# Opening an output projection with half-contractions whose operands were split during attention

**Profiler page.** How to read it: one execution, slowest core, us unless ns; L and a number is a source line. 1 busy time by engine, 2 the same in 40 slices (tenths; PEclk the granted TensorE clock), 3 DMA queues, 4 the chain that set the end, 5 groups by cost and what they waited for, 6 DMA issues and landing times. The chain is left out here.

```text
span 4614.0 us, 57747 instructions
## 1 busy us (share of the span) xinstructions
PE 4031.0 (87%) x19861; PEld 3102.9 (67%) x19861; DVE 2615.2 (57%) x3176; ACT 1869.3 (41%) x2596; POOL 726.8 (16%) x770
## 2 busy tenths in 40 slices
PE   3999997569979999987879999856997999999693
PEld 2788884359956666656758888725996666666473
DVE  5543003457778888874255500045676888888532
ACT  3221111235547777761132211112453777777310
POOL 0011101478510000000000110035863000000000
PEclk9999997789989999998989999967998999999896
DMA  6111113744520000017231111265455000000635
GB/s 238 62 69 68 55 69 128 172 115 135 150 76 21 23 23 23 23 47 206 105 127 69 55 68 69 76 182 136 122 148 129 24 23 23 22 23 16 166 135 205
DMA packets 319745, 418.01 MB, mean 91 GB/s; under 512 B 104336, under 2 KB 254212, under 8 KB 292428
## 3 DMA queue, kind: packets, MB, share of 16 engines
q1 hardware_dynamic: 315232, 386.57, 26.9%
q10 hardware_dynamic: 4352, 29.36, 2.4%
HBM read 267.95 MB, written 147.91 MB: 90 GB/s over the span
## 5 line engine op out<-in xcount | busy, mean ns | idle before, releaser
L1687 DVE TENSOR_REDUCE att_sb_part<-att_banks 128x1 f32<-128x512 f32 x992 | 658.8, 685 | 150.7 <-PE att_banks L1572 142.6
L1675 ACT ACTIVATE att_sb_probs<-att_banks 128x1024 f32<-128x1024 f32 x512 | 524.9, 1025 | 379.3 <-PE att_banks L1598 379.1
L1705 DVE TENSOR_TENSOR att_sb_p_lo<-att_sb_probs,att_sb_p_hi 128x1024 fp32r<-128x1024 f32 x512 | 623.6, 1218 | 22.6 <-ACT att_sb_p_hi L1679 20.5
L1679 ACT ACTIVATE att_sb_p_hi<-att_sb_probs 128x1024 fp32r<-128x1024 f32 x512 | 543.3, 1061 | 16.2
L254 PE MATMUL proj_banks<-proj_sb_h_hi,proj_sb_w_hi 128*128 128x512 f32 x1600 | 518.3, 405 | 6.2 <-DVE proj_sb_w_lo L376 6.2
L254 PE MATMUL proj_banks<-proj_sb_h_lo,proj_sb_w_hi 128*128 128x512 f32 x1600 | 515.6, 403 | 0.0
L254 PE MATMUL proj_banks<-proj_sb_h_hi,proj_sb_w_lo 128*128 128x512 f32 x1600 | 515.5, 403 | 0.0
L376 DVE TENSOR_TENSOR proj_sb_w_lo<-proj_sb_w_raw,proj_sb_w_hi 128x1024 fp32r<-128x1024 f32 x52 | 69.2, 1330 | 640.8 <-ACT proj_sb_w_hi L312 640.8
L996 PE MATMUL dn_banks<-dn_sb_room 128*128 128x128 f32 x3072 | 379.8, 283 | 59.6 <-DMA dn_sb_room<-proj 28.3
L996 PEld LDWEIGHTS dn_banks<-dn_sb_room 128*128 128x128 f32 x3072 | 367.8, 198 | 82.2 <-DMA dn_sb_room<-proj 38.5
L1614 PE MATMUL att_banks<-att_sb_p_hi,att_sb_v_hi 128*65 128x512 f32 x1024 | 406.7, 397 | 12.7 <-DVE att_sb_o L1711 11.3
(11 more groups left out here) (225 smaller groups left out, 5748.9 us busy)
## 6 DMA issues: line engine op xcount, KB each, us to landing
proj<-proj_sb_out SPq DMA_DIRECT2D x52, 1024.0 KB, 4.4
dn_sb_kq<-proj SPq DMA_DIRECT2D x64, 512.0 KB, 5.3
proj_sb_w_raw<-in_w_in SPq DMA_DIRECT2D x52, 516.0 KB, 5.2
dn_sb_room<-proj SPq DMA_DIRECT2D x32, 768.0 KB, 5.2
att_sb_q<-att_q SPq DMA_DIRECT2D x64, 256.0 KB, 2.9
out_sb_x<-x_res SPq DMA_DIRECT2D x16, 1024.0 KB, 7.0
x_res<-out_sb_x SPq DMA_DIRECT2D x16, 1024.0 KB, 4.1
out_sb_w_raw<-in_w_out SPq DMA_DIRECT2D x24, 512.0 KB, 4.9
```

What stands on the lines that cost most here:

```text
L1675: nc.scalar.activation(probs[:, pair % 2], ps[:, 2 * (pair % 2):2 * (pair % 2) + 2, :], ACT.Exp, scale=SCALE).then_inc(s["exp_done"], 1)
L1679: nc.scalar.activation(p_hi[:, pair % SLOTS], probs[:, pair % 2], ACT.Copy).then_inc(s["hi_done"], 1)
L1687: nc.vector.tensor_reduce(part[:, w // NQ, w % NQ:w % NQ + 1], ps[:, 4 + w % 2, :], AX.X, ALU.max) \
L1705: nc.vector.tensor_tensor(p_lo[:, pair % SLOTS], probs[:, pair % 2], p_hi[:, pair % SLOTS].bitcast(F32), ALU.subtract).then_inc(s["lo_done ...
```

**Starting point.**

| what | value |
|---|---|
| time, median of 3 runs (lowest to highest) | 4610.36 us (4608.76 to 4613.35) |
| profiled execution: time, span in the trace | 4615.77 us, 4614.0 us |
| TensorE busy | 4031.0 us (87%) |
| VectorE, ScalarE busy | 2615.2 us (57%), 1869.3 us (41%) |
| GpSimd busy | 726.8 us (16%) |
| mean granted clock of TensorE | 0.934 |
| GpSimd, product of two 128x2048 tiles (L296), mean | 3600 ns |
| VectorE, low part of 128x1024 in attention (L1705), mean of 512 | 1218 ns |
| ScalarE, exponentials of 128x1024 in attention (L1675), mean of 512 | 1025 ns |

**Computes.**

```python
for l in range(DEPTH):                     # DEPTH = 2
    h = _rmsnorm(x, norm_w[l])
    proj = jnp.einsum('btd,dc->btc', h, w_in[l])
    dn_qkv, dn_z, dn_b, dn_a, at_q, at_k, at_v, at_z = jnp.split(proj, splits, axis=-1)
    y_dn = _deltanet_branch(dn_qkv, dn_z, dn_b, dn_a, ...)      # gated with silu(dn_z)
    y_at = _attention_branch(at_q, at_k, at_v, at_z, ...)       # softmax(q k) v, times silu(at_z)
    y = jnp.concatenate([y_dn, y_at], axis=-1)
    x = x + jnp.einsum('btc,cd->btd', y, w_out[l])
return _rmsnorm(x, final_norm_w)
```

**Modification.** Four buffers are now shared by attention and the output projection. During attention, SyncE loads the four delta tiles and the first halves (the delta rows) of the weights of output tiles 0 to 3, and GpSimd splits them. The output stage computes in groups: the delta halves of tiles 0 to 3, then the attention halves of the same tiles, then tiles 4 to 7 whole; x is added to each half's product. Heads and denominators go to two DRAM tensors, and a pair of heads, or of rows of denominators, is one transfer of 128 partitions.

```diff
@@ attention, SyncE @@
-                    sp.dma_start(a.att_o[head, :, bass.ds(at, QB)], o[:, slot % 2, :]).then_inc(s[f"o_stored{slot % 2}"], 16)
+                    sp.dma_start(a.att_o[head, :, bass.ds(at, QB)], o[0:DH, slot % 2, :]).then_inc(s[f"o_stored{slot % 2}"], 16)
+                    sp.dma_start(a.att_den[head, bass.ds(at, QB)], o[DH:DH + 1, slot % 2, :]) \
+                        .then_inc(s[f"o_stored{slot % 2}"], 16)
...
+                sp.wait_ge(s["scores_done"], PAIRS)
+                for k in range(DN_HEADS):
+                    sp.dma_start(c.dn_lo[:, k, :].bitcast(F32), a.dn_o[k]).then_inc(s[f"dn_loaded{k}"], 16)
+                for m in range(W_SLOTS):
+                    if m == 0:
+                        sp.wait_ge(s["v_split"], KV_HEADS)
+                    sp.dma_start(w_raw[:, m, :], out_weights(a, l, m)).then_inc(s[f"w_loaded{m}"], 16)
@@ attention, GpSimd @@
+                for k in range(DN_HEADS):
+                    pool.wait_ge(s[f"dn_loaded{k}"], 16)
+                    nc.gpsimd.tensor_copy(c.dn_hi[:, k, :], c.dn_lo[:, k, :].bitcast(F32)).then_inc(s["dn_rounded"], 1)
+                    pool.wait_ge(s["dn_rounded"], k + 1)
+                    nc.gpsimd.tensor_tensor(c.dn_lo[:, k, :], c.dn_lo[:, k, :].bitcast(F32), c.dn_hi[:, k, :].bitcast(F32),
+                                            ALU.subtract).then_inc(s["dn_split"], 1)
+                for m in range(W_SLOTS):
+                    raw = w_raw[:, m, :]
...
+                    nc.gpsimd.tensor_copy(high, raw).then_inc(s["w_rounded"], 1)
+                    pool.wait_ge(s["w_rounded"], m + 1)
+                    nc.gpsimd.tensor_tensor(low, raw, high.bitcast(F32), ALU.subtract).then_inc(s["w_split"], 1)
@@ output_projection @@
+W_SLOTS = 4
+OUT_GROUPS = ([(u, (u,)) for u in range(W_SLOTS)] + [(u, (W_SLOTS + u,)) for u in range(W_SLOTS)]
+              + [(u, (2 * u, 2 * u + 1)) for u in range(W_SLOTS, KT)])
+X_SLOT = (0, 1, 2, 3, 4, 0, 1, 2)
+HEAD_SLOT = (4, 3, 4, 3)
...
+                def load_heads(k):
+                    if k >= 2:
+                        sp.wait_ge(s["y_lo"], k - 1)
+                    sp.dma_start(x[:, HEAD_SLOT[k], :], a.att_o[2 * k:2 * k + 2].rearrange("h d t -> (h d) t"))                         .then_inc(s[f"tile_loaded{k}"], 16)
...
+                load_heads(0)
+                load_gate(0)
+                load_x(0)
                 sp.wait_ge(s["den_done"], 1)
                 sp.dma_start(a.den_rows.rearrange("h (c p) -> (h c) p", p=P), den_inv[:]).then_inc(s["den_stored"], 16)
-                load_delta(3)
+                load_heads(1)
+                load_gate(1)
                 sp.wait_ge(s["den_stored"], 16)
...
+                load_denominators(0)
+                load_x(1)
+                load_denominators(1)
+                load_gate(2)
+                load_denominators(2)
+                load_heads(2)
+                load_x(2)
+                load_weights(4)
+                load_gate(3)
+                load_denominators(3)
+                load_heads(3)
+                load_weights(5)
+                load_weights(6)
+                sp.wait_ge(s["y_lo"], 4)
+                load_x(3)
+                load_x(4)
+                load_weights(7)
...
+                for g, (_, halves) in enumerate(OUT_GROUPS):
+                    for half in range(2):
+                        if g >= 2:
+                            pe.wait_ge(s["psum_free"], 2 * (g - 2) + half + 1)
+                        for m in halves:
+                            part = weight_half(m)[1]
+                            ys = (y_hi, y_lo) if part else (c.dn_hi, c.dn_lo)
+                            if m >= W_SLOTS and half == 0:
+                                pe.wait_ge(s["w_lo"], m - W_SLOTS + 1)
+                            for k in range(DN_HEADS):
+                                if part and g == W_SLOTS and half == 0:
+                                    pe.wait_ge(s["y_lo"], k + 1)
+                                for term, (w, y) in enumerate(((w_hi, ys[0]), (w_hi, ys[1]), (w_lo, ys[0]))):
...
+                nc.vector.memset(acc[:], 0.0).then_inc(s["summed"], 1)
+                dve.wait_ge(s["den_loaded"], 16)
                 nc.vector.reciprocal(den_inv[:], den[:]).then_inc(s["den_done"], 1)
...
+                add_products(0, 0)
+                add_products(0, 1)
+                scale_heads(0)
+                add_products(1, 0)
+                low_heads(0)
+                add_products(1, 1)
+                scale_heads(1)
+                add_products(2, 0)
+                low_heads(1)
+                low_weights(4)
+                scale_heads(2)
+                add_products(2, 1)
+                low_heads(2)
+                low_weights(5)
+                scale_heads(3)
+                low_heads(3)
+                low_weights(6)
+                add_products(3, 0)
+                add_products(3, 1)
+                low_weights(7)
+                for u in range(KT):
+                    for half in range(2):
+                        add_products(W_SLOTS + u, half)
+                        add_squares(u, half)
...
```

More of the change, by code:

```diff
@@ L445, in scratch @@
     a.dn_o = dram("dn_o", (DN_HEADS, P, SEQ))
-    a.att_o = dram("att_o", (ATT_HEADS, DH + 1, SEQ))
+    a.att_o = dram("att_o", (ATT_HEADS, DH, SEQ))
+    a.att_den = dram("att_den", (ATT_HEADS, SEQ))
     a.den_rows = dram("den_rows", (ATT_HEADS, SEQ))
@@ L1486, in attention @@
              "scores_done exp_done hi_done lo_done pv_done o_copied o_stored0 o_stored1 k_loaded0 k_loaded1 "
-             "k_start k_first0 k_first1 passed "
+             "k_start k_first0 k_first1 passed dn_rounded dn_split w_rounded w_split "
+             + " ".join(f"dn_loaded{k} w_loaded{k}" for k in range(DN_HEADS)) + " "
              + " ".join(f"q_loaded{u} q2_loaded{u}" for u in range(SLOTS)))
@@ L1507, in attention @@
         ps = b.banks()
+        w_raw = v[:].rearrange("p c k d -> p (c k d)").rearrange("p (m n) -> p m n", m=W_SLOTS)
         with nc.Block() as block:
@@ L1551, in _ @@
                 for kv in range(2):
-                    sp.wait_ge(s[f"o_stored{kv}"], 16 * (NB // 2))
+                    sp.wait_ge(s[f"o_stored{kv}"], 32 * (NB // 2))
             @block.gpsimd
@@ L1745, in _ @@
                 for slot in range(1, SLOTS):
-                    one_block(slot, slot, 16 * ((slot - 1) // 2), True)
+                    one_block(slot, slot, 32 * ((slot - 1) // 2), True)
                 with dve.Fori(1, ROUNDS - 1) as j:
                     for slot in range(SLOTS):
-                        one_block(j * SLOTS + slot, slot, j * (16 * SLOTS // 2) + 16 * ((slot - 1) // 2), True)
+                        one_block(j * SLOTS + slot, slot, j * (32 * SLOTS // 2) + 32 * ((slot - 1) // 2), True)
@@ L1750, in _ @@
                 for slot in range(SLOTS):
                     n = NB - SLOTS + slot
-                    one_block(n, slot, 16 * ((n - 1) // 2), slot < SLOTS - 1)
+                    one_block(n, slot, 32 * ((n - 1) // 2), slot < SLOTS - 1)
                 low_part(NB - 1, PAIRS - 1)
-                output(NB - 1, 1, 16 * (NB // 2 - 1))
+                output(NB - 1, 1, 32 * (NB // 2 - 1))
+W_SLOTS = 4
+OUT_GROUPS = ([(u, (u,)) for u in range(W_SLOTS)] + [(u, (W_SLOTS + u,)) for u in range(W_SLOTS)]
+              + [(u, (2 * u, 2 * u + 1)) for u in range(W_SLOTS, KT)])
@@ L1759, in output_projection, with weight_half, group_of, out_weights @@
+N_HALVES = 2 * KT
+X_SLOT = (0, 1, 2, 3, 4, 0, 1, 2)
+HEAD_SLOT = (4, 3, 4, 3)
+def weight_half(m):
+    if m < W_SLOTS:
+        return m, 0
+    return (m - W_SLOTS, 1) if m < 2 * W_SLOTS else (m // 2, m % 2)
+def group_of(m):
+    return m if m < 2 * W_SLOTS else m // 2 + W_SLOTS
+def out_weights(a, l, m):
+    u, part = weight_half(m)
+    return a.w_out[l, u, :, part * DN_HEADS * P:(part + 1) * DN_HEADS * P]
 def output_projection(nc, a, c, l):
[L1764 to L1767, removed]
+    names = ("w_hi w_lo proj_done psum_free squared summed gated scaled y_hi y_lo den_loaded den_done den_stored "
+             + "w_loaded0 w_loaded1 "
+             + " ".join(f"tile_loaded{k}" for k in range(DN_HEADS)) + " "
+             + " ".join(f"xr_loaded{u} x_stored{u}" for u in range(KT)))
@@ L1768, in output_projection @@
     with ExitStack() as stack, semaphores(nc, names) as s:
         b = Buffers(nc, stack, "out")
[L1770 to L1775, removed]
+        y_hi = b.sbuf("y_hi", [P, DN_HEADS, SEQ], F32R)
+        y_lo = b.sbuf("y_lo", [P, DN_HEADS, SEQ], F32R)
@@ L1776, in output_projection @@
+        x = b.sbuf("x", [P, 5, SEQ])
+        sq = b.sbuf("sq", [P, HALF])
         den = b.sbuf("den", [P, P])
         den_inv = b.sbuf("den_inv", [P, P])
+        w_raw = b.sbuf("w_raw", [P, 2, DN_HEADS * P])
+        w_hi, w_lo = c.w_hi, c.w_lo
         acc = c.sq_acc
         ps = b.banks()
```

(175 more changed lines are left out.)

7 lines of the change are left out of this document (3 added, 4 removed).

**Predicted.** TensorE was taken to limit only the output stage's second part, the first waiting for operands. Gains of 48 us plus 2 us a layer, less 3 us a layer and 1 us, sum to 44 us: 4566 us, range 4540 to 4592 us.

**Outcome.** New time over old: 1.0211, so slower.

| what | before | after |
|---|---|---|
| time, median (lowest to highest) | 4611.85 us (4608.76 to 4613.75) | 4709.65 us (4708.84 to 4714.12) |
| profiled execution: time, span | 4615.77, 4614.0 us | 4709.56, 4707.7 us |
| attention, first score matmul to last value matmul, first layer | 1295.66 to 2058.34: 762.7 us | 1295.40 to 2071.01: 775.6 us |
| output stage, first load to last addition of products, first layer | 2063.94 to 2285.78: 221.8 us | 2078.10 to 2338.90: 260.8 us |
| the same, second layer | 4313.19 to 4537.40: 224.2 us | 4375.57 to 4633.48: 257.9 us |

The changed kernel is slower: the ratio is 1.0211, with a 95% interval of 1.0196 to 1.0226, or 98 us. The output stage, which the change should shorten, is 39.0 and 33.7 us longer in the two layers.

A forecast was written before the change was run, and what follows sets the result against it.

The forecast's parts named there:

- The stage's loads move at the full rate of before: Output stage: about 15.3 MB load at 242 to 283 GB/s in about 59 us; last attention operand ready near 71 us.
- the 198 forecast: Output stage: about 127 us of work left after the last attention operand, so products end near 198 us, before 222 us.
- the forecast 71 us: Output stage: last attention operand ready after about 59 us loading, 9 us scaling, rounding and splitting, some 3 us weight split.
- GpSimd's splits cost about 3 us a layer: Attention: GpSimd's estimated 36 us a layer of splits, beside a VectorE with little slack, cost about 3 us a layer.
- TensorE starts at once on the delta halves, 44 us of work: Output stage's opening: TensorE starts without waiting on splits made during attention, 192 matmuls or 44 us.
- The end of the stage is 2 us shorter: End of the output stage: shorter squares return about 2 us a layer.
- More semaphores and a store cost 1 us: Whole change: more semaphores and one more store give back about 1 us.
- The strongest way to the other side: GpSimd and VectorE block each other 36 us in both layers, late transfers leave 10 us a layer: 4662 us; slower 0.07.
- the 24 us a layer: Output stage: products end near 198 us instead of 222 us, a gain of 24 us a layer, 48 us in all.

**Why the prediction was wrong.**

The main cause of the slowdown is one access pattern. The change loads the denominators of two heads in one transfer, `a.den_rows[2 * k:2 * k + 2].unsqueeze(1).broadcast_to([2, DH, SEQ])`, whose outermost dimension is 2, and by the trace it runs on two of sixteen DMA engines: a DMA share of 0.13 at 52 to 54 GB/s, where the full sixteen move 395 GB/s. A megabyte at 54 GB/s takes about 19 us, and there are four of them in each layer. With that one transfer put back as two of 64 partitions, and all the rest of the change kept, the kernel took 4592.09 us for 4709.65: 117.6 us of difference, more than the whole slowdown of 98 us. The kernel before, with that transfer alone, took 4741.39 us, 129.6 us more.

The Trainium skill states this in "DMA: Bandwidth & Descriptors", sections "Why a DMA increments its semaphore by 16 and not by 1" and "Rules for kernel authors": the slowest dimension that isn't 1 sets how many engines a transfer uses, and an outermost dimension of fewer than 16 confines the whole transfer to at most that many. By that rule this transfer gets two engines; the trace agrees, with its share of 0.13. No run kept one transfer and changed only its outermost dimension.

These rows show TensorE taking up the last attention operand in the changed kernel (first row) and, with the denominators in two transfers, VectorE's wait for the third tile of x (second row) and the low part of the last operand (third row):

```profile
2209.38 1.22 PE L1915 MATMUL out_banks<-out_sb_y_hi,out_w_hi 128*128 128x512 f32 x2 [23.72 <-DVE out_sb_y_lo L1959]
...
2129.28 1.23 DVE L1977 TENSOR_TENSOR out_sb_x<-out_banks,out_sb_x 128x1024 f32<-128x1024 f32 x1 [13.91 <-DMA out_sb_x<-x_res]
...
2149.19 2.29 DVE L1961 TENSOR_TENSOR out_sb_y_lo<-out_sb_x,out_sb_y_hi 128x2048 fp32r<-128x2048 f32 x1 [1.96 <-ACT out_sb_y_hi L1938]
```

The prediction's points, one by one:

- *The stage's loads move at the full rate of before* (15.3 MB at 242 to 283 GB/s, the last attention operand split near 71 us). This is the step that failed. It took a rate from transfers whose outermost dimension was 64 or 128 and put it on one whose outermost dimension is 2; the access pattern quoted above shows it. In the changed kernel TensorE took up the last operand 131.3 us after the stage's first load (2209.4 less 2078.1). With the denominators in two transfers the share was 1.01 to 1.02 from 2080 to 2120 us, the last operand came at 74.5 us (2151.5 less 2077.0), and the products ended at 203 and 204 us for the 198 forecast. The form of one transfer was not looked at. That 74.5 us comes so near the forecast 71 us is in part luck. The sum had 59 us of loading and 12 us of work behind it. In the run VectorE got the third tile of x after 52 us and then worked off what was left for the last three pairs, in order, for 22 us. The sum also took a tile of 1,048,576 bytes for one MB; in the GB/s of the rows the 15.3 MB are 16.0, some 3 us more.
- *GpSimd's splits cost about 3 us a layer.* The mechanism was named, the size was wrong. GpSimd was priced at 36 us a layer by a 3.6 us operation of another stage, which multiplies a tile by itself. The trace of the kernel before had a nearer one, ten additions of two different tiles of that size (L523, 4.51 to 6.46 us, mean 5.67 us). That is close to the 5.4 to 5.6 us that a subtraction took in the changed kernel, where GpSimd's rows add up to about 43 us a layer. Attention grew by 12.9 and 11.6 us with the whole change, and by 11.8 and 12.0 us with the denominators in two transfers. With the delta splits left out it was 764.6 us, within 2 us of the 762.7 and 763.9 of before. So 10 to 11 of the 12 us a layer come from GpSimd's operations on the delta tiles, which VectorE waits for; the forecast had 3. The Trainium skill, "SBUF — State Buffer", section "SBUF: two separate sides", calls the port pair that both use an exclusive lock held for a whole instruction, also for a VectorE operation with two SBUF inputs against a GpSimd operation that reads SBUF; the trace agrees: 4.79 us for a low part of 1.22 us, ended 1.08 us after GpSimd's operation, and a reduction from PSUM during a subtraction of GpSimd undisturbed at 0.68 us.
- *TensorE starts at once on the delta halves, 44 us of work.* The start held: the first matmul of the stage came with the stage's first load, at 2078.1 us, 7 us after attention's last, where 16.9 us of waiting stood before. The halves were done some 56 us later, with a pause of 8.0 us for VectorE, which stood at the denominators; with the denominators in two transfers they ran through in 45 us. *The end of the stage is 2 us shorter*: from the last addition to the store of the scales it went from 17.8 to 16.1 us. *More semaphores and a store cost 1 us*: 1.5 us, from 5.6 to 7.1 us between attention's last matmul and the first load.
- *The strongest way to the other side* put a mutual wait of GpSimd and VectorE for the whole 36 us a layer together with late transfers and gave 4662 us, 52 us over the kernel before. Both happened: the first cost 12 us a layer, and the late transfers alone, at 117.6 us, were worth more than the whole 52. Slower had 7%, and the sentence had no mechanism for the lateness.

So the idea of the change was worth less than the sum said, even without the bad transfer. With the denominators in two transfers the kernel took 4592.09 us, 19.7 us under the kernel before, where 44 were forecast: the output stages gave 18.4 and 20.4 us of the 24 us a layer, and attention took 11.8 and 12.0 us for the 3. With GpSimd's delta splits left out as well it took 4563.02 us, 48.8 us under the kernel before; that is no price of the change, since the splits are work that it needs. The change as written lost 117.6 us by one transfer, and some 21 us of attention by GpSimd's operations beside VectorE.

**What to carry to other kernels.**

When two transfers are joined into one, look at what stands outermost in the new access pattern: here a join of rows with a broadcast between (2 x 64 x 2048) ran at a DMA share of 0.13, while with the join of two heads to one tile (128 x 2048) kept, and the rows of denominators loaded apart, the share was 1.01 to 1.02. Take a transfer's rate from rows of the same shape only. And before work is put on an idle GpSimd, see whether VectorE at that time is in operations that read two SBUF tensors and lies close to the limit (here it was busy for 18.2 to 18.3 of 20 us): there the idle engine isn't free, and 43 us of GpSimd cost 12 us.

**What the runs showed of the hardware that was not expected.**

- The transfer on two engines also held up the issue of the next ones. SyncE took 20.27 us for the issue of a gate that took 0.43 us elsewhere in the same stage, and up to 23.83 us for two loads of heads in the kernel before with the paired denominators alone. With the denominators in two transfers the longest row of the queue between 2077 and 2133 us is 1.31 us for two transfers. This may be why the kernel before with that transfer alone lost 65 us a layer where 25 to 45 were expected; no run separates it from the time of the transfer itself.
- The transfers during attention cost TensorE nothing that can be seen: at 402 GB/s and a share of 1.02 it did 86 matmuls in 20 us, and 84 in the kernel before at 11 GB/s.
- Not settled: without the delta splits the output stage was 6.4 and 7.1 us shorter, with nothing in it changed. VectorE waited 7.6 us there for the third tile of x, and 13.9 us with the splits. What makes the same order of loads land sooner wasn't tried. The four runs with the splits differ among themselves by 13 us, and the lengths of these stages are of one execution each.
